# A last store in five parts from two queues, and a one-column logarithm ahead of each norm phase

### What is the reference?

```python
def rmsnorm(x, g):
    xf = x.astype(jnp.float32)
    y = xf * lax.rsqrt(jnp.mean(xf * xf, axis=-1, keepdims=True) + NORM_EPS)
    return (y * g.astype(jnp.float32)).astype(x.dtype)

for l in range(DEPTH):                      # two layers
    h = rmsnorm(x, W['g_mix_norm'][l]) * (1 + sc1) + sh1
    ...                                     # attention, ending in an output projection o
    x = x + g1 * o
    h = rmsnorm(x, W['g_ffn_norm'][l]) * (1 + sc2) + sh2
    x = x + g2 * conv_ffn(h, ...)           # gate: silu(conv(h @ w_gate)), then @ w_down
return rmsnorm(x, W['g_final']), states
```

### Which lines change?

It has two parts, and a tile of 16 float32 columns for the first (64 bytes a partition, allocated fourth from the start, so that nearly all later tiles stand 64 bytes further on).

The first: at the head of `ao_scalar`, ahead of the phase's first square, ACT takes the logarithm of one column of the constant `epsb` into one column of the new tile `warm`. Nothing reads the result, and the instruction waits for nothing. All seven calls get one.

The second: `final` takes the sizes of its parts. The prompt's stay (4, 4) from SP. The last store becomes (2, 2, 2, 1, 1) blocks: parts 0, 2 and 4 are issued by SP, parts 1 and 3 by ACT.

```diff
+        warm = mem.alloc("warm", [16], F32)
...
-        plan = dict(part=0, norm=0, sq=0, rs=0, rp=0)
+        plan = dict(warm=0, part=0, norm=0, sq=0, rs=0, rp=0)
...
             def ao_scalar():
                 done = None
+                A.activation(warm[:, plan["warm"]:plan["warm"] + 1], epsb[:, 0:1], AF.Ln)
+                plan["warm"] += 1
                 for m, ch, h in work:
...
-        def final(N, out):
+        def final(N, out, parts=(4, 4)):
             V.wait_ge(n_rs.sem, N.ready)
+            ends = list(itertools.accumulate(parts))
             for c in range(8):
                 V.scalar_tensor_tensor(N.x(c), N.x(c), cst("gfin", c, c + 1), N.rs[:, 0:512], ALU.mult, ALU.mult
                                        ).then_inc(y_done.sem, y_done.one())
-                if c % 4 == 3:
-                    Y.wait_ge(y_done.sem, y_done.n)
-                    Y.dma_start(out=out[0][:, c - 3:c + 1, :], in_=out[1][:, c - 3:c + 1, out[2]:out[2] + 512]).then_inc(st_y.sem, st_y.dma())
+                if c + 1 in ends:
+                    q = ends.index(c + 1)
+                    a, e = c + 1 - parts[q], (Y, A)[q % 2 if len(parts) > 2 else 0]
+                    e.wait_ge(y_done.sem, y_done.n)
+                    e.dma_start(out=out[0][:, a:c + 1, :], in_=out[1][:, a:c + 1, out[2]:out[2] + 512]).then_inc(st_y.sem, st_y.dma())
...
-        final(NS3, (o_ys, xTs, OWNOFF))
+        final(NS3, (o_ys, xTs, OWNOFF), (2, 2, 2, 1, 1))
```

### What does the profiler show before the change?

The page is one execution under the profiler, slowest core; times in us unless marked ns, Lnnn a source line. Parts: engine busy times, 40 slices in busy tenths (PEclk is TensorE's granted clock), DMA queues, the critical chain, the costliest instruction groups (busy, mean ns, idle before and its releaser), DMA issues.

```text
span 1405.9 us, 24894 instructions; the slowest of 8 cores (1387.3 to 1405.9 us)
## 1 busy us (share of the span) xinstructions
PE 1222.5 (87%) x7479; PEld 631.1 (45%) x7479; DVE 727.9 (52%) x1259; ACT 794.0 (56%) x1302; POOL 108.8 (8%) x183
## 2 busy tenths in 40 slices
PE   2768778788999999989999999989597999888995
PEld 1324434233434444445555555545233444547852
DVE  0477455572354333357666631157756888436732
ACT  2565556657999999755344421173666666334421
POOL 1040000001100000010000000000001111101100
PEclk8897777688999999999999999989697999999998
DMA  9981302215643733073333153650111555817911
GB/s 180 202 171 46 77 16 80 71 38 93 109 86 61 121 61 61 17 132 59 62 61 61 31 96 63 102 105 2 17 26 31 92 91 92 129 23 155 155 23 61
DMA packets 31756, 110.92 MB, mean 79 GB/s; under 512 B 5072, under 2 KB 8560, under 8 KB 30352
## 3 DMA queue, kind: packets, MB, share of 16 engines
q0 software_dynamic: 22736, 86.29, 36.8%
q1 hardware_dynamic: 8896, 23.02, 5.3%
HBM read 188.44 MB, written 5.83 MB: 138 GB/s over the span
## 4 chain that ended last, share of the span: by engine, by line
PE 74%; DVE 10%; issue 7%; ACT 5%; DMA 4%; POOL 0%; DVEq 0%; ACTq 0%; POOLq 0%; another core or an unknown queue 0%
PE ps L1621 17%; PE ps L1697 12%; PE ps L822 11%; PE ps L838 10%; PE ps L1986 6%; PE ps L1145 4%; PE ps L1056 3%; DMA wkv<-w_kv 3%; PE ps L448 2%; ACT pt L874 2%; PE ps L619 1%; PE ps L1797 1%; PE ps L1965 1%; PE ps L1116 1%; DVE ot L934 1%
## 5 line engine op out<-in xcount | busy, mean ns | idle before, releaser
L874 ACT ACTIVATE pt<-ps 128x772 bf16<-128x772 f32 (+7 forms) x496 | 353.4, 741 | 77.1 <-PE ps L838 67.6
L1621 PE MATMUL ps<-h2s,wup 128*128 128x387 bf16 (+3 forms) x1408 | 199.0, 301 | 5.7 <-DMA wup<-w_up_r 2.8
L1621 PEld LDWEIGHTS ps<-h2s,wup 128*128 128x128 bf16 x1408 | 136.9, 97 | 66.9 <-issue 7.8
L1634 ACT ACTIVATE ct<-ps,consts 128x386 f32<-128x386 f32 (+2 forms) x110 | 71.3, 649 | 138.1 <-PE ps L1621 99.9
L380 DVE TENSOR_TENSOR mod<-ps,consts 128x4 f32<-128x4 f32 x48 | 6.5, 161 | 206.3 <-PE ps L822 169.2
L1659 DVE SCALAR_TENSOR_TENSOR ct<-ps,consts,ct 128x256 f32<-128x256 f32 (+3 forms) x110 | 64.9, 590 | 72.0 <-ACT ct L1634 71.9
L1697 PE MATMUL ps<-actT,wdn 128*128 128x386 bf16 (+1 forms) x528 | 99.3, 343 | 0.0
L1986 PE MATMUL ps<-h2p,wup 128*128 128x512 bf16 x352 | 93.0, 394 | 2.6 <-DVE ct L2008 2.6
L441 ACT ACTIVATE sqr<-xTs 128x386 bf16<-128x386 f32 (+2 forms) x56 | 28.3, 510 | 115.4 <-DVE xTs L1027 115.4
L1027 DVE SCALAR_TENSOR_TENSOR xTs<-ps,mod,xTs 128x386 f32<-128x386 f32 (+2 forms) x56 | 33.4, 599 | 109.0 <-PE ps L1697 83.7
L838 PE MATMUL ps<-QbT,KbT 96*128 96x386 bf16 x320 | 77.9, 324 | 8.6 <-ACT pt L874 3.5
(11 more groups left out here) (249 smaller groups left out, 1882.8 us busy)
## 6 DMA issues: line engine op xcount, KB each, us to landing
wup<-w_up_r POOLq DMA_DIRECT2D x66, 512.0 KB, 5.2
wa<-w_mod POOLq DMA_DIRECT2D x36, 512.0 KB, 6.5
wdn<-w_down_r POOLq DMA_DIRECT2D x8, 704.0 KB, 7.6
wdx<-w_down_r POOLq DMA_DIRECT2D x8, 704.0 KB, 14.1
wm<-w_mod POOLq DMA_DIRECT2D x8, 512.0 KB, 14.9
woute<-w_out_e POOLq DMA_DIRECT2D x2, 2048.0 KB, 23.8
xTs<-xc SPq DMA_DIRECT2D x2, 1544.0 KB, 25.9
wino<-w_in_o POOLq DMA_DIRECT2D x1, 2560.0 KB, 19.9
```

The source lines that it names most:

```text
L874: A.activation(pt[t % npt][:nk, :, a:b], ps[:nk, h.b:h.b + 2, a:b], AF.Exp, scale=un["scale"]).then_inc(h.empty, 1)
L1621: ins = T.matmul(banks[h.b][:, 0:c1 - c0], wup[q % 4][:, kc, w0:w0 + 128], U["h"][:, kc, c0:c1], start=(kc == 0), stop=(kc == 7))
L1634: A.activation(ct[i % 4][:, 0:v1 - v0], banks[hg.b][:, s_:s_ + v1 - v0], AF.Identity, bias=cb[:, jj:jj + 1], scale=cw[:, jj, 1:2]).then_in ...
```

### How long did it take before?

| | us |
|---|---|
| median of 3 runs | 1396.03 (1393.19 to 1396.61) |
| profiled execution, whole | 1406.95 |
| its span, slowest core (core 4) | 1405.9 |
| spans of the eight cores | 1387.3 to 1405.9 |

### What was predicted before the run?

PE was taken to bound the kernel (three quarters of the chain), so ACT edits pay only where PE or the end waits. 1.28 + 1.14 + 0 + 1.71 - 0 = 4.1 us off 1396.03 gave 1391.9, range 1389.0 to 1395.5.

### Faster or slower?

The edit hardly moved the run time (-0.44%).

The changed kernel takes 1390.95 us in the median, beside 1395.44 us for the kernel before: ratio 0.9956, 95% interval 0.9943 to 0.9970, or 6.1 us less (4.2 to 8.0). One of the six runs, 1508.6 us, stood in the chip's slower state (one die at a granted clock near 0.84) and is left out of the ratio. The medians themselves lie only 4.5 us apart, so 6.1 should be read with its interval. Run again beside three variants it gave 0.9964 (0.9953 to 0.9974). The forecast was a median of 1391.9 us, 4.1 us or 0.3% less.

The account below looks back on a forecast made before the run.

Parts of the forecast that it names:

- The early logarithm's own price: Seven added one-column ACT instructions ahead of phases' first squares: 0 under cover, up to 0.2 us in the one open place.
- The end: After PE's last sum: the last logarithm comes without a table load before it, gaining 1.28 us on the chain.
- The projection: Layer 1's output projection: without the load between two chunks' squares, PE's late sum comes on time, gaining 1.14 us.
- Layer 0's down projection: The load there was already hidden, with 0.57 us of slack before the next square, so moving it gives 0.
- The store: Last store in five parts: parts ready earlier, moved with no pause, land at 8.48 instead of 10.19 us, gaining 1.71.
- The moved tiles: Nearly all tiles move by 64 bytes: effect taken as 0, with 1 us either way for DMAs.
- The sum: Whole kernel: 1.28 + 1.14 + 0 + 1.71 - 0 = 4.1 us less, about 0.3%.
- (a): Last store does not pay: pauses or a slow first ACT DMA leave it 0 to 0.9 us; 1393.1 us; chance 0.11.
- (b): Layer 1's output projection: the stall becomes another wait, for a square or weight load; total gain 3.0 us; chance 0.07.
- (c): The early logarithm does nothing, as the table loads again at the real logarithm; gain 1.7 us, 1394.3; chance 0.03.
- (d): Each table switch costs ACT 1.38 us more than the rows show, a drain; gain 6.9 us, 1389.1; chance 0.04.
- (e): A PE that idles less is granted a lower clock, making the kernel slower, up to 1401.7 us; chance 0.05.

Follow-up runs that it names:

- forced switch: The changed kernel plus a one-column Silu on ACT behind the last square of the last down projection; that projection with its norm took 45.35 us, against 43.21.

### Why was the prediction right, and where a step was off?

- **The early logarithm's own price, nothing:** right. 7 x 0.2 us on ACT, and no stretch grew. At the one open place, the prompt's projection of layer 0, PE's first sum has no wait on core 3 and one of 0.54 us for the square on core 0, beside 0.40 on core 4 of before; the stretch that holds it differs between executions by more than 0.2 us, so a fraction of that isn't excluded.
- **The end, 1.28 us:** right, 44.49 to 43.21, and the last logarithm alone gives it alone.
- **The projection, 1.14 us:** right, 1.17. The spare time of 0.14 us was enough, and the gain stayed: the stretch behind it did not grow, as the table above shows. The weight load behind it is waited for as before (the row answers to the earlier trace rows, 2.76 us there):

```profile
1268.47 2.69 PE L1624 MATMUL ps<-h2s,wup 128*128 128x258 bf16 x23 [2.43 <-DMA wup<-w_up_r]
```

- **Layer 0's down projection, 0:** right, 104.25 us in every kernel.
- **The store, 1.71 us:** that parts which are ready earlier end the store earlier was right; the size was off, and this is the step that missed. The sum issued the third part at about 4.2, as soon as it was ready, and let all five follow each other with no pause, to end at 7.88 and land at 8.48. SP issued that part at 4.57, in its stop; the engines had run out of data, paused for a quarter to a third of a microsecond, ended at 8.2, and the cores without a remainder end at 8.8 to 8.9. That accounts for the first 0.3 us. The prediction took the lateness of the second half before (5.89 instead of 5.44) for SP being held by the part ahead, in proportion to its size, and looked for it at the last part; it came at the third (the last was issued at 5.46), and its 0.46 us does not depend on the size. A share that drops between the parts stood among its own signs of being wrong, and the share did drop, once. The rest is that in some executions one engine lags further, to 10.3, which no term had. Over the five kernels with five parts from two queues (40 core records) the stretch is 9.24 us, over the five with two halves from SP 10.57: 1.33 us, in the middle of the stated bounds, 0.9 to 1.8.
- **The moved tiles, 0:** right within the noise; a gain above 0.7 us is ruled out by the tile alone.
- **The sum:** 1.17 + 1.28 + 1.33 = 3.8 us by the stretches, 0.27%; forecast 4.1. The timings gave 6.1 and 5.0, and 4.5 without the moved tile. The first is above the sum, which lies just outside its interval (4.2 to 8.0) and inside the other two. That the median came out near the forecast is in part luck: a store term that was too large by 0.4 us and a term that was left out stood against each other. The term left out is PE's clock behind the weight wait, 1.6 us on the cores that have it, and the slowest core of each kernel without the fourth logarithm was such a core. An estimate from these rows, 3.8 + 1.6 = 5.4 us, lies inside all three intervals; for the logarithms alone it is 2.45 + 1.6, about 4, where 3.4 (1.8 to 5.0) was measured. No timing is fine enough to prove it. That the two lengths of layer 1's attention are drawn a little more favourably with the change can't be excluded with 7 of 24 against 36 of 88.
- **The rivals:** (a), the store not paying, fell with the store alone at 8.94 us in the profile (its timing is too coarse to say); (b) with the projection's 15.45 and a weight wait that did not grow; (c) with the loads all at the new line; (d), the drain, with the forced switch. (e), the clock, did not turn against the change but, behind the weight wait, for it: the prediction had looked for a fall only. The two profiled spans differ by 19 us, of which the change holds some four to five; the rest goes with the clock.

The Trainium skill's section "What ACT_TABLE_LOAD costs" in "ScalarE: Activation LUTs" gives a drain of about 1380 ns beside the load. In the forced switch two loads with an operation between them show 0.01 to 0.02 us around each, and the stretch grew by 2.1 us; an estimate from the page's figure is 4.9; the measurement decides. The Trainium skill's rule in "DMA: Bandwidth & Descriptors", section "SWDGE vs HWDGE vs iDMA", that a second issuing engine saves only issuing time, is borne out: 8.95 us with one queue, 8.94 and 8.96 with two.

### What carries over to other kernels?

A table load can be moved by an operation of one column, whose result nobody reads, into any earlier idle stretch of ACT, as long as what runs in between asks for no load of its own (here squares); it pays where the load's row stands directly between a sum and what waits for it, and nothing where the next operation waits for something later anyway (0.57 us of slack was enough). Where a stall of PE goes, look at PE's clock behind the next long wait too: here that was worth more than the stall, on the cores that had it. A last store should be cut so that its first part leaves as soon as there are data; the cut paid 1.3 us, the second queue nothing. A late DMA issue should be read against the end of the wait before it, and not put down to the DMA ahead. Two profiled executions whose clocks differ can't be subtracted: stretches between named lines, over all cores and several kernels, give the terms to a few hundredths of a microsecond where timings give the sum to one or two.

### What was not expected of the hardware?

- SP stops once for 0.46 us in the last stretch, on every core of every kernel, after the wait that follows its first store there. With a DMA issue next, that issue is late (5.89 for 5.44, 4.57 for 4.10, 3.25 for 2.76); with two parts and the last from ACT, it falls between the last landing (9.8) and the end (10.3).
- A stall of 1 us on PE, taken out, left PE at 2.4 GHz behind a weight wait some 55 us later, in 17 of 17 cores against 0 of 11, and was worth 1.6 us there.
- One DMA engine of the sixteen can lag the others by a microsecond or more at the end (share 0.06): the last stretch of kernels with two halves reached 11.8 us for it, that of kernels with five parts 10.3.
- Layer 1's attention has two lengths 4 to 5 us apart, from core to core, with less or more of it at 1.2 GHz (0.91 and 0.89 in the mean); between two executions of one core that is about as much as the whole change.
